# Partial sums of squares for four RMSNorms moved from TensorE to GpSimd in a two-layer decoder trunk

### What does this kernel compute?

```python
def rms_norm(x, g):
    xf = x.astype(jnp.float32)
    y = xf * lax.rsqrt(jnp.mean(xf * xf, axis=-1, keepdims=True) + EPS)
    return (y * g.astype(jnp.float32)).astype(x.dtype)
...
    for i in range(DEPTH):
        y = rms_norm(h, mix_norm[i])
        j = i // N_MIXERS
        if i % N_MIXERS == 0:
            h = h + gmlp_mixer(y, a_w_in[j], a_v_gain[j], a_w_s[j], a_b_s[j], a_w_out[j])
        else:
            h = h + moba_mixer(y, b_w_qkv[j], b_w_o[j])
        h = h + conv_ffn(rms_norm(h, ffn_norm[i]), ffn_w_up[i], ffn_conv_w[i], ffn_conv_b[i], ffn_w_down[i])
    return rms_norm(h, final_norm)
```

### What does the change do?

In norms 1 to 4 GpSimd adds the squares of chunks 0 to 6 of each tile, in a chain of six adds with an f32 total, and writes the last as bf16 in the place of chunk 6's square. TensorE sums that tile and chunk 7's square: two matmuls to a token tile in place of eight. Norm 0 stays. A buffer of squares is now freed by the add that read it. Norm 3 has four such buffers in place of eight.

```diff
+ADDED = [(g, tt, c) for g, tt, c in SQ if g and 0 < c < 7]
+SUMMED = [(g, tt, c) for g, tt, c in SQ if not g or c > 5]
...
-SUMS_BEHIND = {4: ((1, 6), (1, 7)), 5: ((0, 0), (0, 1)), 6: ((0, 2), (0, 3), (0, 4)), 7: ((0, 5),)}
+SUMS_BEHIND = {4: ((1, 6), (1, 7)), 5: (), 6: (), 7: ()}
...
         for c in cs:
-            if c == 0 and g == 3:
+            first = c == (6 if g else 0)
+            if first and g == 3:
                 pe_take(e, "stat", tt)
-            elif c == 0 and tt >= 2:
+            elif first and tt >= 2:
                 e.wait_ge(rs_ln.sem, rs_ln.at[g, tt - 2])
-            if act_squares(g, tt, c):
+            if (g, tt, c) in ADDED:
+                e.wait_ge(sq_added.sem, sq_added.at[g, tt, c])
+            elif act_squares(g, tt, c):
                 e.wait_ge(sq_act.sem, sq_act.at[g, tt, c])
...
-                    pe_sums(e, 2, 0, (7,))
-                    pe_sums(e, 2, 1, (7,))
+                    pe_sums(e, 2, 0, (6, 7))
+                    pe_sums(e, 2, 1, (6, 7))
...
-            if half == 0 and dc >= 1:
-                pe_sums(e, 2, tt, (dc - 1,))
...
-                            pe_sums(e, g, 3, (6, 7) if l == 0 else CHUNKS)
+                            pe_sums(e, g, 3, (6, 7))
...
     def square_slot_free(e, g, tt, c):
         if (g, tt, c) in SQ_BEFORE:
-            e.wait_ge(stat_mm.sem, stat_mm.at[SQ_BEFORE[g, tt, c]])
+            g, tt, c = SQ_BEFORE[g, tt, c]
+            if g and c < 6:
+                e.wait_ge(sq_added.sem, sq_added.at[g, tt, max(c, 1)])
+            else:
+                e.wait_ge(stat_mm.sem, stat_mm.at[g, tt, c])
...
+        def add_squares(g, tt, c):
+
+            if not 0 < c < 7:
+                return
+            e.wait_ge(sq_act.sem, sq_act.at[g, tt, c])
+            if (g, tt, c) != ADDED[0]:
+                e.wait_ge(sq_added.sem, sq_added.at[g, tt, c] - 1)
+            squares = sqb3 if g == 3 else sqb
+            total = t1[:, tt % 2, :] if g == 2 else (acc3 if g == 3 else acc)[:, :]
+            e.tensor_tensor(out=squares[:, SQ_SLOT[g, tt, 6], :] if c == 6 else total, in0=squares[:, SQ_SLOT[g, tt, 0], :] if c == 1 else total,
+                            in1=squares[:, SQ_SLOT[g, tt, c], :], op=ALU.add).then_inc(sq_added.sem, 1)
...
+        for c in CHUNKS:
+            load_through(("Wo%d" % c, 0))
+            for tt in range(2):
+                add_squares(2, tt, c)
...
         load_through(("Wqk0", 0))
+        for tt in TILES:
+            for c in CHUNKS:
+                add_squares(1, tt, c)
...
         load_through(("Wob1_0", 0))
+        for tt in TILES:
+            for c in CHUNKS:
+                add_squares(3, tt, c)
```

More of the change, by code:

```diff
@@ L90 @@
 SQ += [(g, tt, c) for g in (1, 3, 4) for tt in TILES for c in CHUNKS]
[L91 to L97, removed]
+ADDED = [(g, tt, c) for g, tt, c in SQ if g and 0 < c < 7]
+SUMMED = [(g, tt, c) for g, tt, c in SQ if not g or c > 5]
+SQ_SLOT, SQ_BEFORE = {}, {}
+for _own in ([k for k in SQ if k[0] != 3], [k for k in SQ if k[0] == 3]):
+    for _n, _k in enumerate(_own):
+        SQ_SLOT[_k] = _n % 4
+        if _n >= 4:
+            SQ_BEFORE[_k] = _own[_n - 4]
 NT = [(g, tt) for g in NORMS for tt in TILES]
-SUMS_BEHIND = {4: ((1, 6), (1, 7)), 5: ((0, 0), (0, 1)), 6: ((0, 2), (0, 3), (0, 4)), 7: ((0, 5),)}
+SUMS_BEHIND = {4: ((1, 6), (1, 7)), 5: (), 6: (), 7: ()}
 def tile_by_tile(tiles):
@@ L357, in build_nc @@
         vh.append(alloc("vh%d" % s_, [128, 16, 130], BF16))
-    sqb3 = alloc("sqb3", [128, 8, 512], BF16, at=set_at)
-    rs3 = alloc("rs3", [128, 2, 512], F32, at=set_at + 8192)
+    sqb3 = alloc("sqb3", [128, 4, 512], BF16, at=set_at)
+    rs3 = alloc("rs3", [128, 2, 512], F32, at=set_at + 4096)
+    acc3 = alloc("acc3", [128, 512], F32, at=set_at + 8192)
     top = alloc("top", [128, 8, 8], F32)
@@ L377, in build_nc @@
     r2 = alloc("r2", [128, 2, 512], F32, at=late)
+    acc = alloc("acc", [128, 512], F32, at=late + 4096)
     an = alloc("an", [128, 2, 2, 2, 128], BF16, at=late + 4096)
@@ L430, in build_nc @@
     sq_dve = sig("sq_dve", [k for k in SQ if not act_squares(*k)])
-    stat_mm = sig("stat_mm", SQ)
+    stat_mm = sig("stat_mm", SUMMED)
+    sq_added = sig("sq_added", ADDED)
     rs_ln = sig("rs_ln", NT)
@@ L548, in pe_sums @@
                 e.wait_ge(setup.sem, setup.at["ones"])
-            e.matmul(bank, lhsT=ones[:, :], rhs=(sqb3 if g == 3 else sqb)[:, SQ_SLOT[g, tt, c], :], start=c == 0,
+            e.matmul(bank, lhsT=ones[:, :], rhs=(sqb3 if g == 3 else sqb)[:, SQ_SLOT[g, tt, c], :], start=first,
                      stop=c == 7).then_inc(stat_mm.sem, 1)
@@ L796, in pe_extra @@
         elif what == "stat":
-            pe_sums(e, 3, at[0], CHUNKS)
+            pe_sums(e, 3, at[0], (6, 7))
         else:
@@ L1361, in pool_program @@
         load_through(("Wup0_0", 0))
+        for tt in (2, 3):
+            for c in CHUNKS:
+                add_squares(2, tt, c)
         load_through(("Wd0_1_0", 0))
@@ L1384, in pool_program @@
         load_rest("Wd1_1_%d", 1, wxd, 4)
+        for tt in TILES:
+            for c in CHUNKS:
+                add_squares(4, tt, c)
     def sp_program(e):
```

### Where does the old version spend its time?

How to read it: one execution, slowest core, us unless ns; L and a number is a source line. 1 busy time by engine, 2 the same in 40 slices (tenths; PEclk the granted TensorE clock), 3 DMA queues, 4 the chain that set the end, 5 groups by cost and what they waited for, 6 DMA issues and landing times.

```text
span 1829.1 us, 29957 instructions; the slowest of 8 cores (1817.8 to 1829.1 us)
## 1 busy us (share of the span) xinstructions
PE 1688.4 (92%) x9456; PEld 831.8 (45%) x9632; DVE 1260.1 (69%) x2056; ACT 990.9 (54%) x1695; POOL 182.2 (10%) x233
## 2 busy tenths in 40 slices
PE   5999999999999999998787889888889999999996
PEld 1454445444444444443455554555434444444442
DVE  4466428459993499936676776777689992599926
ACT  3742483149880288814354551555659970488713
POOL 0011101100000000000222221222000000000000
PEclk8999999999999999999999999999999999999998
DMA  8546545902212322160221123112222212222215
GB/s 211 104 65 88 115 58 76 134 13 45 35 25 40 50 44 35 26 120 1 51 32 40 34 53 67 26 42 48 49 35 36 43 25 43 47 35 43 36 21 184
DMA packets 45544, 103.98 MB, mean 57 GB/s; under 512 B 3728, under 2 KB 16016, under 8 KB 44752
## 3 DMA queue, kind: packets, MB, share of 16 engines
q0 software_dynamic: 23040, 68.17, 25.4%
q1 hardware_dynamic: 22352, 33.90, 6.0%
HBM read 159.59 MB, written 10.62 MB: 93 GB/s over the span
## 4 chain that ended last, share of the span: by engine, by line
PE 80%; DVE 8%; issue 5%; DMA 3%; ACT 2%; POOL 1%; DVEq 0%; ACTq 0%; SPq 0%; POOLq 0%
PE pb L669 16%; PE pair L669 16%; PE pair L689 9%; PE pb L689 6%; PE pair L596 6%; PE pair L631 4%; PE pair L582 4%; PE pb L745 3%; DMA mrep2d<-maskrows 3%; PE pb L786 2%; PE pb L834 2%; PE pb L582 2%; PE pb L738 2%; PE pb L549 2%; PE pair L810 2%
## 5 line engine op out<-in xcount | busy, mean ns | idle before, releaser
L669 PE MATMUL pb<-yT,wslot 128*128 128x512 bf16 x1380 | 309.9, 379 | 2.5 <-DVE yT L1097 0.9
L669 PE MATMUL pair<-yT,wslot 128*128 128x512 bf16 x1380 | 309.8, 379 | 1.5
L1165 DVE SCALAR_TENSOR_TENSOR tu<-au,cst,tu 128x512 f32<-128x512 f32 x352 | 262.3, 745 | 16.9 <-ACT tu L952 4.6
L1165 DVE SCALAR_TENSOR_TENSOR tg<-ag,cst,tg 128x512 f32<-128x512 f32 x352 | 261.5, 743 | 5.3 <-ACT tg L952 4.9
L994 ACT ACTIVATE pT<-pair 128x1024 bf16<-128x1024 f32 (+1 forms) x160 | 150.0, 939 | 158.7 <-PE pair L810 155.0
L669 PEld LDWEIGHTS pb<-yT,wslot 128*128 128x128 bf16 x1408 | 137.7, 98 | 167.8 <-issue 2.4
L669 PEld LDWEIGHTS pair<-yT,wslot 128*128 128x128 bf16 x1408 | 137.8, 98 | 166.0
L1340 POOL DMA_DIRECT2D wslot<-wts x148 | 83.2, 563 | 1224.1 <-PE pb L669 621.8
L868 ACT ACTIVATE sqb<-hT 128x512 bf16<-128x512 f32 x132 | 77.3, 622 | 211.7 <-DVE hT L1173 86.3
L745 PE MATMUL pb<-yT,wslot 128*128 128x512 bf16 x503 | 128.1, 384 | 7.8 <-DVE r L1210 4.4
L689 PE MATMUL pair<-actT,wslot 128*128 128x512 bf16 x603 | 134.4, 379 | 0.7
(11 more groups left out here) (130 smaller groups left out, 2374.5 us busy)
## 6 DMA issues: line engine op xcount, KB each, us to landing
wslot<-wts POOLq DMA_DIRECT2D x84, 512.0 KB, 6.3
wslot<-wts POOLq DMA_DIRECT2D x40, 256.0 KB, 4.5
wslot<-wts POOLq DMA_DIRECT2D x24, 352.0 KB, 5.0
hT<-xT SPq DMA_DIRECT2D x8, 1024.0 KB, 10.0
mrep<-maskrows SPq DMA_DIRECT2D x16, 384.0 KB, 10.3
outT<-hT SPq DMA_DIRECT2D x3, 2048.0 KB, 7.5
mrep<-maskrows SPq DMA_DIRECT2D x8, 512.0 KB, 8.6
wxd<-wts POOLq DMA_DIRECT2D x8, 352.0 KB, 9.0
```

Of the source, the lines that this page charges most:

```text
L669: mm = e.matmul(pb[bank], lhsT=wu[:, k, b, :], rhs=yT[:, k, ts(tt)], start=k == 0, stop=k == 7)
L1165: e.scalar_tensor_tensor(out=t[:, i, :], in0=a[:, lo:lo + 512], scalar=cw(l, chunk, k), in1=t[:, i, :], op0=ALU.mult, op1=ALU.add).then_in ...
```

### What were the times without the change?

| what | value |
|---|---|
| median of 3 runs | 1834.87 us |
| lowest of the 3 | 1832.64 us |
| the profiled execution's own time | 1830.65 us |
| its span | 1829.1 us |
| TensorE (PE) busy | 1688.4 us, 92% |
| VectorE (DVE) busy | 1260.1 us, 69% |
| ScalarE (ACT) busy | 990.9 us, 54% |
| GpSimd (POOL) busy | 182.2 us, 10% |
| chain that ended last, by engine | PE 80%, DVE 8%, issue 5%, DMA 3%, ACT 2%, POOL 1% |

### What was predicted before the run?

TensorE was taken to set the pace, with the adds' loop between engines as limit in norms 1 and 4. The terms 2 x 2.5 - 4 - 3.5 = -2.5 us gave 1830 us, range 1816 to 1842.

### What happened to the run time?

Slower: a run takes 0.87% more time than it did.

The changed kernel took 1851.69 us (median of 7, 1843.61 to 2062.51) against 1833.16 us for the kernel before in the same comparison. The ratio is 1.0087, with a 95% interval of 1.0066 to 1.0109: about 16 us slower. The medians and ranges still hold a few executions in which a whole die ran slow; the ratios leave these out, so ratios are what is compared here.

The account below looks back on a forecast made before the run.

Parts of the forecast that it names:

- The saving: Norms 1 to 4: 24 sums fewer in each, 20.6 us were TensorE alone the limit, to about 1814 us.
- The adds as a link in the loop: Norms 1 and 4: square, six chained adds and sums take about 12.5 us a tile against 11.5 before; +2.5 us each.
- the 1343 and 1475 assumed: Times in ns of GpSimd's rope adds, taken for the new adds; six make 9.3 us with handoffs.
- so the adds mostly hide: ... -4: Norm 2: rounds of 4 x 3.45 us of matmuls cover the adds; 24 x 0.215 less about 1.2 of stall, -4 us.
- -3.5 in norm 3: Norm 3: squares spread over attention, partly bound by VectorE and ScalarE; a gain of 3.5 us.
- The way named for a slower end: Adds take 1.8 us beside VectorE; every loop grows 2 us more, some eight on the path, ending near 1848 us.

Follow-up runs that it names:

- the wait alone: The changed kernel with all its waits, but two iota that read nothing in place of each add; ratio 0.9936 to the kernel before, median 1823.35 us.

### Why was the prediction wrong?

The prediction said 1830 us, a gain of 2 or 3; the change cost 0.87%, about 16 us (1851.69 against 1833.16 us). The main cause is that GpSimd's adds, which read SBUF, slow the multiplies of VectorE that read two tiles in SBUF (from 752 to 891 and from 745 to 1056 ns on average). The prediction charged the adds to TensorE's waits alone and put what they do to VectorE at nothing. With the adds running on tiles that nobody reads or waits for, the kernel stood at 1.0007 of the time before; with the adds taken out, at 0.9893. That is 1.14%, 21 us, for the company alone, as the slowing of VectorE beside the adds is called here: about the whole saving in TensorE. The waits for the adds make the rest, 1.0087 - 1.0007 = 0.80% or 15 us.

- **The saving, 96 sums of 0.215 us or 20.6 us if TensorE were the limit everywhere: right.** Without the adds the kernel ran at 0.9893 (0.9866 to 0.9919), 19.6 us under the time before.
- **The adds as a link in the loop: right in kind and in size.** A round (from the sums of one token tile to those of the next) of norm 4 was forecast at 12.5 us and took 12.4, and norm 4 was forecast to lose 2.5 and lost 89.8 - 86.8 = 3.0. The adds of a round took 1160 ns ahead of VectorE's multiplies and 1430 beside them, near the 1343 and 1475 assumed. But the forecast held the loop to be the only cost, and so its near-right number in norm 4 is in part luck: of the 10.3 us over the kernel without adds, the wait alone makes 4.3, the company alone 4.8, and the two together a little more.
- **"so the adds mostly hide: ... -4" in norm 2: this is the step that failed.** The adds did fit into TensorE's rounds there, and the first up-projection began 5.8 us sooner. But the stretch behind it became 4.6 us longer (152.3 to 156.9): the sums put between the first up-projections wait, through ScalarE's squares, for VectorE's residual adds, and these stood behind multiplies at 2.8 us for two. With norm 2 alone changed the kernel gained nothing, 1.0003 (0.9992 to 1.0015); its multiplies took 4.8 us more, and that stretch was 4.7 us longer. An add that hides from TensorE does not hide from VectorE.
- **-3.5 in norm 3: wrong in sign, and the largest miss in us.** From the last P x V to the last up-projection the time grew by 406.4 - 399.9 = 6.5 us. Two steps failed here. The sums were hardly on the path: half of them lie in this stretch, and with no adds at all it shrank by only 0.5. And the prediction had no wait here, but TensorE stood 5.7 us for the adds of the last tile. Against the kernel without adds, the company alone made this stretch 3.5 us longer and the wait alone 4.0.
- **The clock: not in the sum at all.** While TensorE waited for the adds it stood still, and the granted clock fell. On the profiled core it went to 0.50 (the 1.2 GHz level) behind a gap of 4.1 us in norm 1, came back to 1.00 (2.4 GHz), and then lay near 0.81 for some 150 us. The four cores with that stretch took 1840.9 to 1851.9 us, the other four of the same execution 1830.0 to 1841.0, and the eight of the kernel before 1817.8 to 1829.1. With 94 matmuls of no use put into the gaps the long stretch was gone and the ratio fell from 1.0087 to 1.0048, though TensorE did more work. So about half of what the waits cost (0.80%; each ratio is uncertain by some 0.2%) came by way of TensorE's gaps and the clock behind them. The waits without the company agree: they cost 0.9936 - 0.9893 = 0.43%, and no such stretch showed.
- **The way named for a slower end, adds of 1.8 us beside VectorE, to about 1848 us: the time fits, the reason does not.** The adds were 1.32 us on average (126.5 us over 96); it was VectorE that became slow beside them.

That it is GpSimd's reading, and not its being busy, was shown by replacing every add by two iota (each writes a 128x512 tile of f32 numbers), which write SBUF and read nothing: the multiplies went back from 891 and 1056 ns to 753 and 745, and with all the waits of the changed kernel kept it ran at 0.9936 (0.9915 to 0.9958) of the time before. The waits alone would have left a gain of 12 us. The Trainium skill states the rule in "SBUF — State Buffer", section "SBUF: two separate sides": GpSimd shares a pair of ports with VectorE, and an operation of VectorE with two SBUF inputs and one of GpSimd that reads SBUF lock each other out for a whole instruction. The traces here agree: in norm 4 the longest multiply rose from 751 to 1646 ns, an operation of 0.28 us in attention took 1.26 when it met an add of 1.15, the adds from PSUM stayed at 689 to 691, and beside GpSimd's writes the multiplies kept their 745 to 754 ns.

What stays open: why the stretch at 0.81 came on some cores (0, 1, 4 and 5 in the profiled execution, at 0.78 to 0.79 over 120 us) and hardly on the others. It came with the adds and their waits together and went when the gaps were filled. The gap of 4.1 us in norm 1 is there on all eight cores, so the gap alone does not explain it; what sets the stretch off was not tried.

### What carries over to other kernels?

Before work that reads SBUF is given to an idle GpSimd, ask what VectorE does in the same microseconds. Here its operations with two SBUF inputs paid (1.2 to 1.4 times as long on average in the norms), however well the new work hid behind TensorE, and in norm 2, where TensorE waited for VectorE in the end, 4.8 us of slower multiplies came out as 4.7 us of time. A chain of dependent operations put between two engines is compared with the round it must fit into, stage by stage; where it was longer here, filling TensorE's gaps with idle matmuls gave back 7 us, so a gap can cost more than its length. Two cheap kernels tell such costs apart: the moved work run on scratch tiles that nobody waits for, and the waits kept with work that reads nothing from SBUF.

### What did the runs show of the hardware?

- A 128x512 multiply of two f32 tiles in SBUF took 745 ns alone and 1056 ns on average in norm 4 beside GpSimd's adds; a 128x512 add with one operand in PSUM took 0.68 us beside the same adds. The slowing goes both ways: in one round of norm 4 GpSimd's first two adds, begun ahead of VectorE's multiplies, took 1.16 us each and the four beside them 1.42 to 1.43.
- A 128x256 operation of VectorE on two bf16 tiles in SBUF, at most 0.293 us before, took 1.26 us when it began just after a GpSimd add of 1.15 us, and ended 0.16 us after that add.
- Iota of GpSimd (558 and 564 ns), each of which writes as many elements as an add, left VectorE's multiplies at 745 and 754 ns.
- The granted clock has a long stretch at 0.81, between the 1.2 and 2.4 GHz levels. In the changed kernel's execution, 880 to 1000 us, cores 4 and 5 had 0.79 where core 2 had 1.00, in the same program:

```profile
core 2: us, PE busy (x), PEclk, DMA share, GB/s
880.00:1000.00 120.00, 100.94 (x965) 1.00 0.21 49
...
core 4: us, PE busy (x), PEclk, DMA share, GB/s
880.00:1000.00 120.00, 108.48 (x874) 0.79 0.18 39
```
